# Inverting 32x32 triangular blocks by doubling on TensorE instead of by elimination on VectorE

### What does this kernel compute?

```python
kb = kc * bc[..., None]
m_low = jnp.where(strict, jnp.einsum('nbhik,nbhjk->nbhij', kb, kc) * decay, 0.0)
a_mat = m_low + jnp.eye(c, dtype=f32)
u = lax.linalg.triangular_solve(a_mat, vc * bc[..., None], left_side=True, lower=True, unit_diagonal=True)
w = lax.linalg.triangular_solve(a_mat, kb * jnp.exp(gc)[..., None], left_side=True, lower=True, unit_diagonal=True)
```

### Which lines change?

The 30 steps of elimination go. The inverse of each 32x32 piece is now built by doubling, as the inverses of size 64 and 128 already are. Level 0 is set by masks on VectorE (the identity less the masked piece). For each of the levels 1 to 4 and each half g, TensorE multiplies the masked piece by the inverse so far (y, 64 matmuls of 32x32), ScalarE copies y out of PSUM, TensorE multiplies by the inverse again (z, 64 matmuls), and VectorE subtracts z and transposes the result. GpSimd makes the masked pieces of levels 2 to 4. The pieces are now copied into `inner` contiguously and with their sign unchanged, and the constants grow by five masks of 128x32. `link(...)` makes VectorE wait for the operation in it.

```diff
+    for lev in range(5):
+        m = level_mask(lev, True)
+        out[f"inner{lev}"] = np.concatenate([m[32 * r:32 * r + 32, 32 * r:32 * r + 32] for r in range(4)], axis=0)
...
-        lanes = ring[:, spare[0], 0:1024]
-        rank1 = ring[:, spare[0], 1024:2048]
+        ml = ring[:, spare[0], :].rearrange("p (l n) -> p l n", l=4)
...
-                        last = act.mul(inner_turned[q, TT * h:TT * h + TT, :], c4(mt[:, h, :])[q, :, q], -1.0)
+                        last = act.copy(blocks(inner, 32)[q, TT * h:TT * h + TT, :], c4(mt[:, h, :])[q, :, q])
...
+        def mask32(lev, n):
+            return C(f"inner{lev}").rearrange("p (o n) -> p o n", o=1).to_broadcast([P, n, 32])
...
                 pool.memset(x64[0:64, :, :], 0.0).then_inc(zero_set, 1)
+                for lev in range(2, 5):
+                    for g in range(NG2):
+                        pool.tensor_tensor(blocks(part(ml[:, lev - 1, :], g), 32), blocks(part(inner, g), 32),
+                                           mask32(lev, 16), ALU.mult).then_inc(m_set, 1)
                 pool.wait_ge(zero_set, 1)
                 for g in range(NG2):
                     es = slice(16 * g, 16 * g + 16)
-                    pool.wait_ge(t_set, g + 1)
+                    pool.wait_ge(t_set, 2 * 4 + g + 1)
...
                 link = chain(dve, "inner_chain")
-                row = lanes.rearrange("p (i j) -> p i j", j=32)
+                eye = C("eye32").rearrange("p (o n) -> p o n", o=1).to_broadcast([P, 16, 32])
                 for g in range(NG2):
-                    link(dve.transpose(part(lanes, g), part(inner, g)))
-                for j in range(1, 31):
-                    n = 31 - j
-                    step = rank1[:, 0:n * j].rearrange("p (i k) -> p i k", k=j)
-                    link(dve.tensor_tensor(step, row[:, j + 1:32, j:j + 1].to_broadcast([P, n, j]),
-                                           row[:, j:j + 1, 0:j].to_broadcast([P, n, j]), ALU.mult))
-                    link(dve.tensor_tensor(row[:, j + 1:32, 0:j], row[:, j + 1:32, 0:j], step, ALU.add))
-                link(dve.memset(lanes[:, 0:1024:33], 1.0))
-                turned = xt32.rearrange("p (e i) -> p i e", i=32)
-                for g in range(NG2):
-                    dve.transpose(turned[:, 16 * g:16 * g + 16, :], row[:, 16 * g:16 * g + 16, :]).then_inc(x_set2, 1)
-                dve.wait_ge(x_set2, NG2)
-                for g in range(NG2):
+                    link(dve.tensor_tensor(blocks(part(xt32, g), 32), blocks(part(inner, g), 32), mask32(0, 16), ALU.mult))
+                    link(dve.tensor_tensor(blocks(part(xt32, g), 32), eye, blocks(part(xt32, g), 32), ALU.subtract))
                     dve.transpose(part(x32, g), part(xt32, g)).then_inc(t_set, 1)
+                    dve.tensor_tensor(blocks(part(ml[:, 0, :], g), 32), blocks(part(inner, g), 32), mask32(1, 16),
+                                      ALU.mult).then_inc(i_set, 1)
+                for lev in range(1, 5):
+                    for g in range(NG2):
+                        n = 2 * (lev - 1) + g + 1
+                        dve.wait_ge(z_done, n)
+                        dve.tensor_tensor(part(x32, g), part(x32, g), bank(2 * g + 1), ALU.subtract).then_inc(x_set2, 1)
+                        dve.wait_ge(x_set2, n)
+                        dve.transpose(part(xt32, g), part(x32, g)).then_inc(t_set, 1)
...
             def _(act):
+                for lev in range(1, 5):
+                    for g in range(NG2):
+                        act.wait_ge(y_done, 2 * (lev - 1) + g + 1)
+                        act.copy(part(y32, g), bank(2 * g)).then_inc(y_out, 1)
...
             def _(pe):
+                def small(b, g, lhs, rhs):
+
+                    for e in range(16 * g, 16 * g + 16):
+                        for r in range(4):
+                            q = slice(32 * r, 32 * r + 32)
+                            at = b * 512 + 32 * (e % 16)
+                            last = pe.matmul(psum[q, at:at + 32], lhs[q, e, :], rhs[q, e, :], start=True, stop=True)
+                    return last
+
+                for lev in range(1, 5):
+                    for g in range(NG2):
+                        if lev == 1:
+                            pe.wait_ge(i_set, g + 1)
+                        else:
+                            pe.wait_ge(m_set, 2 * (lev - 2) + g + 1)
+                        pe.wait_ge(t_set, 2 * (lev - 1) + g + 1)
+                        small(2 * g, g, blocks(ml[:, lev - 1, :], 32), x_b).then_inc(y_done, 1)
+                    for g in range(NG2):
+                        pe.wait_ge(y_out, 2 * (lev - 1) + g + 1)
+                        small(2 * g + 1, g, xt_b, y_b).then_inc(z_done, 1)
                 for g in range(NG2):
-                    pe.wait_ge(t_set, g + 1)
+                    pe.wait_ge(t_set, 8 + g + 1)
```

More of the change, by code:

```diff
@@ L1978, in blocks @@
             return ap.rearrange("p (e n) -> p e n", n=n)
-        lanes = ring[:, spare[0], 0:1024]
-        rank1 = ring[:, spare[0], 1024:2048]
+        ml = ring[:, spare[0], :].rearrange("p (l n) -> p l n", l=4)
         inner, xt32, x32, y32 = (ring[:, spare[1], 1024 * i:1024 * i + 1024] for i in range(4))
-        inner_turned = inner.rearrange("p (i e) -> p e i", e=NE)
         pair64 = cv[:, 4:8, :].rearrange("p a n -> p (a n)")
@@ L2177, in program @@
         W = 512
-        x_set2, t_set = sem("x_set2"), sem("t_set")
+        m_set, i_set, y_done, y_out, z_done, x_set2, t_set = (
+            sem(n) for n in ("m_set", "i_set", "y_done", "y_out", "z_done", "x_set2", "t_set"))
         sub_done, sub_out, cross_done, corner_set, side_set, full_set, zero_set = (
```

### What does the profiler show before the change?

One profiled execution on the slowest core, in us unless ns is written; L12 is line 12 of the kernel. 1 busy time (PEld: TensorE's weight loads), 2 busy tenths in 40 slices (PEclk: granted clock), 3 DMA queues, 4 the chain that ended last, 5 costly groups with the idle time before them and its releaser, 6 DMA issues. The chain is left out here.

```text
span 2527.3 us, 30968 instructions
## 1 busy us (share of the span) xinstructions
PE 2334.6 (92%) x13050; PEld 1771.6 (70%) x13050; DVE 1008.6 (40%) x1727; ACT 739.4 (29%) x1241; POOL 152.9 (6%) x189
## 2 busy tenths in 40 slices
PE   6999999889999999983989999999987998999997
PEld 3545555868888778883777888878764556788885
DVE  2022366343333337556134423423336653442433
ACT  2123211232222224314133423322114552431331
POOL 0004100000000000011000000000013440000000
PEclk8999999799999999986589999999987999999999
DMA  7140014012132113000022222212210004122210
GB/s 300 67 191 34 1 68 155 28 76 86 74 117 100 51 67 129 38 34 1 15 99 88 100 92 85 90 70 100 73 29 1 1 2 166 67 100 100 100 67 34
DMA packets 17114, 195.88 MB, mean 78 GB/s; under 512 B 2000, under 2 KB 3152, under 8 KB 5072
## 3 DMA queue, kind: packets, MB, share of 16 engines
q1 hardware_dynamic: 15824, 189.67, 19.9%
q10 hardware_dynamic: 1152, 4.23, 0.4%
HBM read 189.70 MB, written 2.10 MB: 76 GB/s over the span
## 5 line engine op out<-in xcount | busy, mean ns | idle before, releaser
L1698 DVE TENSOR_TENSOR wsp_mlp<-ring,wsp_mlp 128x1024 fp32r<-128x1024 f32 x128 | 156.9, 1226 | 437.5 <-ACT wsp_mlp L1660 437.5
L1660 ACT CAST wsp_mlp<-ring 128x1024 fp32r<-128x1024 f32 x128 | 134.3, 1049 | 348.7 <-PE psum L1645 344.3
L1642 PE MATMUL psum<-hs_mlp,wsp_mlp 128*128 128x512 f32 x512 | 201.4, 393 | 8.1 <-DVE hs_mlp L1531 8.1
L1642 PE MATMUL psum<-acts_mlp,wsp_mlp 128*128 128x512 f32 x512 | 202.4, 395 | 0.0
L1644 PE MATMUL psum<-hs_mlp,wsp_mlp 128*128 128x512 f32 x512 | 201.1, 393 | 0.0
L1645 PE MATMUL psum<-hs_mlp,wsp_mlp 128*128 128x512 f32 x512 | 200.9, 392 | 0.0
L1644 PE MATMUL psum<-acts_mlp,wsp_mlp 128*128 128x512 f32 x512 | 199.2, 389 | 0.0
L1645 PE MATMUL psum<-acts_mlp,wsp_mlp 128*128 128x512 f32 x512 | 199.2, 389 | 0.0
L1698 DVE TENSOR_TENSOR wsp_ffn<-ring,wsp_ffn 128x1024 fp32r<-128x1024 f32 x66 | 80.9, 1226 | 237.3 <-ACT wsp_ffn L1660 237.3
L424 PE MATMUL psum<-hsev,wspev 128*128 128x512 f32 x672 | 157.3, 397 | 3.9 <-DVE wspev L404 3.9
L424 PEld LDWEIGHTS psum<-hsev,wspev 128*128 128x128 f32 x672 | 128.9, 192 | 31.9 <-DVE wspev L404 4.7
(11 more groups left out here) (423 smaller groups left out, 3930.3 us busy)
## 6 DMA issues: line engine op xcount, KB each, us to landing
ring<-weights SPq DMA_DIRECT2D x85, 2048.0 KB, 8.1
ring<-weights SPq DMA_DIRECT2D x3, 1024.0 KB, 4.8
xT<-xin SPq DMA_DIRECT2D x2, 1024.0 KB, 7.0
cst<-consts ACTq DMA_DIRECT2D x1, 1841.0 KB, 13.9
ring<-weights SPq DMA_DIRECT2D x1, 1280.0 KB, 5.2
mixT<-ctxin ACTq DMA_DIRECT2D x1, 1024.0 KB, 15.3
ring<-weights SPq DMA_DIRECT2D x2, 512.0 KB, 3.4
arena<-arena_low SPq DMA_DIRECT2D x8, 128.0 KB, 2.4
```

What stands on the lines that cost most here:

```text
L1642: pe.matmul(tile_bank(g, j), w_hi, src[:, 0, k0 + i, :], start=(first and i == 0), stop=False)
L1660: act.copy(wsp[:, q % 2, 0, :], raw_view(q)).then_inc(s["w_hi"], 1)
L1698: dve.tensor_tensor(wsp[:, q % 2, 1, :], raw_view(q), wsp[:, q % 2, 0, :].bitcast(F32), ALU.subtract).then_inc(s["w_lo"], 1)
```

### What were the times without the change?

| | before |
|---|---|
| median of 3 runs | 2523.23 us (2520.39 to 2529.14) |
| profiled execution | 2529.14 us, span 2527.3 us |
| PE busy in the span | 2334.6 us (92%) |
| DVE busy | 1008.6 us (40%) |
| ACT busy | 739.4 us (29%) |
| POOL busy | 152.9 us (6%) |

### Faster or slower?

Change in run time: +1.3%.

| | before | after |
|---|---|---|
| median | 2524.39 us (2520.39 to 2529.14) | 2556.19 us (2554.14 to 2559.82) |
| profiled execution | 2529.14 us, span 2527.3 us | 2556.63 us, span 2554.8 us |

The kernel is slower: ratio 1.0128, 95% interval 1.0109 to 1.0146, some 32 us.

A forecast was written before the change was run, and what follows sets the result against it. VectorE alone was taken to bound the old stage, and TensorE's instruction arrival to decide the new one. Head and levels net +4.2, copies -3, stops +9.8: +11 us, 2534 us, range 2520 to 2552.

The forecast's parts named there:

- VectorE alone bounds this stage in the kernel before: Elimination block: TensorE idle until the last two transposes, VectorE sets the time; removing its 60 operations saves 26.35 us.
- Four blocks side by side, 1.7 us a pass, 6.9 us a level: Doubling levels: all four blocks of one e run together, 1.7 us a half pass, four half passes 6.9 us.
- A head of 2.9 us on VectorE, 30.5 us in all before the next size: Before the first matmul: four VectorE operations on 128x512, 2.9 us; with four levels 30.5 us, 4.2 us more.
- 3 us back from contiguous copies on ScalarE: ScalarE's strided copies ahead of the block, the last twelve 5.13 us: written contiguously, they and earlier ones return 3 us.
- One stop of 1.23 us for each 512 instructions, 9.8 us: Doubling's 4096 added TensorE instructions: one stop for issue per 512, 8 stops, costing 9.8 us.

### Why the prediction had the direction right and the size wrong

The main cause of the slowdown is the supply of TensorE's instructions. The doubling (each 32x32 inverse built up in four levels of matmuls instead of by elimination on VectorE) adds 4096 loads and matmuls in some 56 us. They arrived at 256 every 3.3 to 3.9 us, 3.58 on average, nearly twice the 1.93 us in which TensorE ran them. With half of the blocks left out of the products, everything else kept, TensorE no longer stopped and the kernel took 2531.78 us instead of 2556.19 us: some 24.4 us of the 32 are that. The trace shows about the same amount: 14 stops of 23.1 us together in the new matmuls, and one of 1.6 us behind them. A stop is no fixed price: in a kernel with as many instructions and twice the columns in nearly all of them, passes of 1.94 us were followed by stops of 1.4 to 2.1 us, and one of 3.04 us by a stop of 0.68 us.

The Trainium skill, "Runtime: NRT & Kernel Launch", section "Instruction fetch mechanics", says that instructions come in blocks of 16 KiB, 256 instructions, each fetched while the one before runs. The trace agrees: 13 packets of 16 KB came in 13 steps of 256 instructions. The same section of the Trainium skill calls the cost of crossing a block boundary mostly hidden; here 1.4 to 2.0 us showed at each, and the measurement decides.

Point by point:

- *VectorE alone bounds this stage in the kernel before.* Right: the 26.35 us from the start of the block to TensorE's first matmul of the next size went, and what replaced them set the time.
- *Four blocks side by side, 1.7 us a pass, 6.9 us a level.* A pass of four blocks took 1.93 us to the end of its last record, as long as one of two blocks, so they do run side by side. A level took 14.1 us; 6.9 us was seen only where instructions did not bind, 6.99 us with two blocks of each matrix and 6.91 us with one.
- *A head of 2.9 us on VectorE, 30.5 us in all before the next size.* Too small. The first matmul came 3.76 us after the block began, and that of the second 16 matrices 4.5 us after it, 2.6 us of which TensorE stood idle. Of VectorE's operations on 128x512 the subtraction from the identity took 1.47 us each time, and the first masking 1.59 us for the second 16 matrices against 0.69 for the first 16. GpSimd cleared a tile and made its masks beside them; whether that slowed them was not tried. With half of the blocks left out, so without stops, it was 34.40 us from the block's start to the next size, 8.05 us more than the elimination, where 4.2 had been forecast. So head and passes alone already lose to the elimination.
- *3 us back from contiguous copies on ScalarE.* Right in kind, a little low: the block begins 3.75 us earlier, a copy takes 294 ns instead of 417.
- *One stop of 1.23 us for each 512 instructions, 9.8 us.* This is the step that failed. That TensorE would wait for its instructions was right; how often and how long was not. The term was read from a single stop in the kernel before, the first after TensorE had stood idle for 36 us. Some 535 records ran ahead of that stop, and some 533 ahead of the first one in the kernel after, so its distance tells what was at hand at the start (our reading) and not when the next stop comes. In the stream that lasted, a stop came at every 256 instructions, not at every 512, and took 1.65 us on average: 23.1 us for 14, and 24.7 us with the one behind, instead of 9.8. The kernel before held a hint: three instruction packets began at about 1192, 1196 and 1199.5 us, 3.5 to 4 us apart. But TensorE used its instructions there at nearly that pace (some 250 records in 3.47 us), so this alone did not show a limit.

To the start of the next size: -3.75 (copies) + 8.05 (head and passes) + 25.6 (the rest of the 60.00 us that this stage took, against 34.40 with half of the blocks left out) = +29.9 us. That is what the two traces show, 1190.98 to 1220.88. At the first matmul of the scan over chunks the two are 32.4 us apart, with one more stop of 1.6 us on the way. Behind that they close to 27.5 us: the scan itself, unchanged code, took 20.5 us at a granted clock of 0.91 after, and 29.6 us at 0.50 before, and later stages lost some 4 us of that again. In the doubling with one of the four blocks of each matrix the scan was slow again, 29.6 us, and with two of them fast, 20.5 us. Whether the change had a part in the clock of that stretch is open; the medians, 32 us apart, do not show a lasting gain from it.

Also open is why an arrival takes 3.5 us. The trace shows its parts. In the 13 steps the transfer of the packet began some 1.15 us after TensorE had begun a stretch and took some 1.05 us (1.8% of 16 engines' 46.5 us, over 13 packets), and TensorE began the next stretch some 1.4 us after its end; for one, TensorE began at 1172.92, the packet at 1174.0 and TensorE again at 1176.38. It looks as if a block were asked for only when the one before it is begun, but no run tried that. Nothing else asked the DMA engines for much: one other packet came in this time.

### What carries over to other kernels?

Count the instructions of a matmul stage as well as its columns. A 32x32 product in f32 cost four records here, and a stream of TensorE's instructions that ran faster than 256 in 3.5 us waited for the rest, whatever its tiles could do side by side. An idle wait named "issue" in the middle of a dense stretch, with instruction packets on the queue, is the sign; price it by the time from one beginning to the next in a stream that stops again and again, not by the one stop that a short stretch shows.

### What did the runs show of the hardware that was not expected?

- Some 533 loads and matmuls after a long wait ran without a stop for instructions (256 from 1164.64, and 277 from 1169.15 after a wait for data), some 535 in the kernel before, and every 256 after that ended in one. Short bursts therefore hide what a long stream pays.
- With 64 moving columns in all but the last matrix of each pass the granted clock was 1.00 for most of this stage, 0.60 and 0.55 in two windows of 4 us; with 32 it stayed at 0.50, with as many instructions. A pass took 1.94 us against 1.93, and a level 14.4 us against 14.1.
- One and the same masking on VectorE took 0.69 us for the first 16 matrices, beside GpSimd's clearing of a tile, and 1.59 us for the second 16, beside GpSimd's masks (8.51 us for six). But another masking of the same shape took 0.83 us beside those masks, so that GpSimd was at work does not explain it. The cause was not tried.
